# A two-layer hybrid mixer on eight cores: attention lags, pooling edges, merge order, layer-norm sums and the rotary product are changed together

### What does this kernel compute?

```python
# A: latent attention, 8 heads, 128 + 64 (rotary) wide
q = (rms_norm(q_a) @ w_qb); q_pe = apply_rope(q_pe); k_pe = apply_rope(k_pe)
y_a = softmax(q k^T * scale) v * silu(g_a)
# B: y_b = b_gate * dwconv3(c_gate * x_conv) * silu(g_b)
# C: centred mean over 2/4/8/16 valid positions, minus the token
mean = (csg[:, hi] - csg[:, lo]) / (hi - lo)
y_c = einsum('blgc,gcd->blgd', mean - xf, pool_w) * pool_scale * silu(g_c)
# D: u = glu_a * sigmoid(glu_b)
u = silu(layer_norm(depthwise_conv31(u)));  y_d = u * silu(g_d)
outs = einsum('blic,icd->blid', stack([y_a, y_b, y_c, y_d]), w_bproj)
merged = sum(sigmoid(merge_logits) * outs, axis=2)
x = x + gate * (merged @ w_out)      # shift, scale, gate = silu(cond) @ w_ada + b_ada
```

### What does the change do?

- Attention: scores run two items ahead, transposes come two steps and value products three steps after their item.
- Pooling: the interior is scaled by a constant, the 8 positions at each edge by a table held in SBUF; the pooling weight is loaded as four pieces, one for each channel group; the gate of branch C is projected later than its input, into one buffer.
- Merge: the branches come in the order A, B, D, C; only the product of C waits for all branches.
- Layer norm: VectorE adds up values and squares chunk by chunk; two matmuls for each half sum over partitions.
- Rotary: the plain and the swapped weight columns stand side by side, so one 128-wide product gives both halves.
- The modulation blocks of layer 1 are computed in pass (0, 0), before in pass (0, 1).

```diff
-        ADA_AT = {(0, 0): (0, range(8, 12)), (0, 1): (1, range(0, 12))}
+        ADA_STEPS = [(0, nb) for nb in range(8, 12)] + [(1, nb) for nb in range(12)]
...
 # PE, low_rank
+                            group(bk(b), [(wsw[:, c, h, :], qn_v(g, c, *sl)) for c in range(4)], key)
...
-                        if gs.GEN:
-                            key = (l, g, "qw_", h, th)
-                            b = claim(key, dve_tile, key)
-                            group(bk(b, parts=64), [(wsw[:, c, h, :], qn_v(g, c, *sl)) for c in range(4)], key)
...
 # PE, attention
-                for i in range(n_it + 2):
-                    if i + 1 < n_it:
-                        scores(i + 1)
+                scores(1)
+                for i in range(n_it + 3):
+                    if 0 <= i - 3 < n_it:
+                        values(i - 3)
                     if 0 <= i - 2 < n_it:
-                        values(i - 2)
-                    if 0 <= i - 1 < n_it:
-                        turn(i - 1)
+                        turn(i - 2)
+                    if i + 2 < n_it:
+                        scores(i + 2)
...
 # PE, branch_d
+                b_units(l, g, 0, ("bg", "gb"))
                 for th in range(gs.NH):
...
-                    group(bk(b), [(ones, vv_v(g, c, *sl)) for c in range(8)], key)
+                    group(bk(b), [(ones, lsum_v(0, th))], key)
...
-                    group(bk(b), [(ones, lsq_v(c)) for c in range(8)], key)
+                    group(bk(b), [(ones, lsum_v(1, th))], key)
...
 # PE, branch_c
-                    n = wt(("poolw", l, g))
+                    n = wt(("poolw", l, g, gi))
...
-                        stage1(c + 2)
+                        stage1("xp", c + 2)
                     if c % 2 == 1:
+                        stage1("gc", c - 1)
+                        stage1("gc", c)
                         stage3(c // 2)
...
 # PE, merge
-                pe.wait_ge(dve_tile, (l, g, "ydone"))
...
-                        for i in range(4):
+                        for i in (0, 1, 3, 2):
...
+                            pe.wait_ge(dve_tile, (l, g, "ydone") if i == 2 else (l, g, "yb", 7))
...
 # ACT, branch_d, after each chunk's bias
+                        a.activation(out=lsq_v(n), in_=bk(bank_of[key]), func=AF.Square, bias=pcol(l, "dwb", c)).then_inc(*act_tile.up((l, g, "lsq", c, th)))
...
 # DVE
-            def rotate(b1, b2, c1, c2, out, key):
...
-                tt_(u, bk(b1, parts=64), c1, ALU.mult, key + ("u",))
-                tt_(v, bk(b2, parts=64), c2, ALU.mult, key + ("v",))
+            def rotate(b, table, out, key):
...
+                tt_(u, bk(b), table, ALU.mult, key + ("u",))
                 own()
-                tt_(out, u, v, ALU.add, key)
+                tt_(out, u[0:64], u[64:128], ALU.add, key)
...
-                for i in range(n_it + 2):
+                for i in range(n_it + 3):
...
-                    j = i - 2
+                    j = i - 3
...
+                def sums(c):
...
+                            tt_(s1, s1, vv_v(g, c, *sl), ALU.add, (l, g, "ls1", c, th))
+                            tt_(s2, s2, lsq_v(n), ALU.add, (l, g, "ls2", c, th))
...
 # DVE, branch_c
-                    tt_(tmp, padv(cur, gs, 0), sv(icb_v(gi, gs.T), gs), ALU.mult, (l, g, "ic", c))
...
-                    tt_(sv(pooled_v(g, gi, cc), gs), tmp, padv(A, gs, 0), ALU.subtract, (l, g, "pooled", c))
...
+                    d.scalar_tensor_tensor(out=out, in0=mid, scalar=0.5 / (1 << gi), in1=padv(A, gs, 0), op0=ALU.mult, op1=ALU.subtract).then_inc(
+                        *dve_tile.up((l, g, "pin", c)))
+                    for e in range(2):
+                        tt_(etmp_v(gs.nseq, e), mid[:, :, e * 248:e * 248 + 8], ict_v(gs.nseq, gi)[:, :, e * 8:e * 8 + 8], ALU.mult, (l, g, "pe", c, e))
+                    own()
+                    tt_(out[:, :, 0:8], etmp_v(gs.nseq, 0), padv(A, gs, 0)[:, :, 0:8], ALU.subtract, (l, g, "pl", c))
+                    tt_(out[:, :, 248:256], etmp_v(gs.nseq, 1), padv(A, gs, 0)[:, :, 248:256], ALU.subtract, (l, g, "pooled", c))
```

More of the change, by code:

```diff
@@ L134, in build_program @@
         d_x = [S(f"d_x{i}") for i in range(3)]
-        d_rope = [S(f"d_rope{i}") for i in range(4)]
+        d_rope = [S(f"d_rope{i}") for i in range(2)]
         d_mask = [S(f"d_mask{i}") for i in range(2)]
@@ L138, in build_program @@
         d_kvo = [S(f"d_kvo{i}") for i in range(8)]
-        d_invc = [S(f"d_invc{i}") for i in range(2)]
+        d_invc = S("d_invc")
         d_gbc = S("d_gbc")
@@ L282, in weight_source @@
             if kind == "poolw":
-                return pool_w[l], 2048
+                return pool_w[l][:, key[3] * 512:(key[3] + 1) * 512], 512
             if kind == "bp":
@@ L434, in low_rank @@
                             n += 1
-                        group(bk(b, parts=64), [(wqc(c, 1024 + h * 64, 1024 + h * 64 + 64), qn_v(g, c, *sl)) for c in range(4)], key)
-                        if gs.GEN:
-                            key = (l, g, "qw_", h, th)
-                            b = claim(key, dve_tile, key)
-                            group(bk(b, parts=64), [(wsw[:, c, h, :], qn_v(g, c, *sl)) for c in range(4)], key)
+                            group(bk(b, parts=64), [(wqc(c, 1024 + h * 64, 1024 + h * 64 + 64), qn_v(g, c, *sl)) for c in range(4)], key)
                 for q in range(3):
@@ L449, in low_rank @@
                 for th in range(gs.NH):
-                    proj(l, g, "kpe", 0, th, "dve", (l, g, "kpr", th), M=64)
-                    if gs.GEN:
-                        key = (l, g, "kpw", th)
+                    if not gs.GEN:
+                        proj(l, g, "kpe", 0, th, "dve", (l, g, "kpr", th), M=64)
+                    else:
+                        key = (l, g, "kpe", 0, th)
+                        w_last[wt(("kpe", l, g))] = key
                         pe.wait_ge(dve_tile, (l, g, "ksw"))
-                        b = claim(key, dve_tile, key)
+                        b = claim(key, dve_tile, (l, g, "kpr", th))
                         kw = ksw_v().rearrange("p (k d) -> p k d", k=16)
-                        group(bk(b, parts=64), [(kw[:, k, :], hT_v(g, k, th * 512, th * 512 + 512)) for k in range(16)], key)
+                        group(bk(b), [(kw[:, k, :], hT_v(g, k, th * 512, th * 512 + 512)) for k in range(16)], key)
                 if gs.GEN:
@@ L620, in stage3 @@
                             b = claim(key, dve_tile, key)
-                            group(bk(b), [(wv[:, gi * 2 + kc, dc * 128:(dc + 1) * 128], pooled_v(g, gi, kc, *sl)) for kc in range(2)], key)
+                            group(bk(b), [(wv[:, kc, dc * 128:(dc + 1) * 128], pooled_v(g, gi, kc, *sl)) for kc in range(2)], key)
                     w_last[n] = key
-                stage1(0)
-                stage1(1)
+                stage1("xp", 0)
+                stage1("xp", 1)
                 for c in range(8):
                     if c + 2 < 8:
-                        stage1(c + 2)
+                        stage1("xp", c + 2)
                     if c % 2 == 1:
+                        stage1("gc", c - 1)
+                        stage1("gc", c)
                         stage3(c // 2)
@@ L894, in branch_d @@
                 own()
-                act.wait_ge(pe_tile, (l, g, "cv", 7, gs.NH - 1))
+                b_gate(l, g, 0)
                 for th in range(gs.NH):
[L897 to L900, removed]
                     act.wait_ge(pe_tile, (l, g, "l1", th))
@@ L904, in branch_d, with b_gate @@
                     a.activation(out=rstd_v(th), in_=rstd_v(th), func=AF.Sqrt, bias=epsT[:], scale=1.0).then_inc(*act_tile.up((l, g, "sd", th)))
+            def b_gate(l, g, c):
+                if c >= 2:
+                    act.wait_ge(dve_tile, (l, g, "yb", c - 2))
+                for th in range(GS[g].NH):
+                    evict(bgs_v(c, th * 512, th * 512 + 512), (l, g, "bg", c, th))
             def ln_apply(l, g, c):
@@ L922, in branch_b @@
                     ln_apply(l, g, c)
[L923 to L926, removed]
+                    if c >= 1:
+                        b_gate(l, g, c)
                     for th in range(gs.NH):
@@ L944, in stage1, with stage2 @@
                         evict(hv_pad(bufA_o(c), gs, th), (l, g, "xp", c, th), sp_in=True)
[L945 to L948, removed]
+                def stage2(gi):
+                    if gi >= 1:
+                        act.wait_ge(dve_tile, (l, g, "pw", gi * 2 - 1, gs.NH - 1))
+                    for cc in range(2):
+                        for th in range(gs.NH):
+                            evict(gcs_v(g, cc, th * 512, th * 512 + 512), (l, g, "gc", gi * 2 + cc, th), AF.Silu)
                 def hv_pad(off, gs_, th):
@@ L966, in merge @@
                 n = 0
-                act.wait_ge(dve_tile, (l, g, "ydone"))
                 for j in range(16):
                     for th in range(gs.NH):
-                        for i in range(4):
```

(53 more changed lines are left out.)

118 lines of the change are left out of this document (54 added, 64 removed).

### What does the profiler show before the change?

The page is one execution under the profiler, slowest core; times in us unless marked ns, Lnnn a source line. Parts: engine busy times, 40 slices in busy tenths (PEclk is TensorE's granted clock), DMA queues, the critical chain, the costliest instruction groups (busy, mean ns, idle before and its releaser), DMA issues.

```text
span 6197.9 us, 67683 instructions; the slowest of 8 cores (6160.2 to 6197.9 us)
## 1 busy us (share of the span) xinstructions
PE 5421.2 (87%) x25100; PEld 2476.8 (40%) x25100; DVE 2146.3 (35%) x3302; ACT 1581.6 (26%) x2927; POOL 484.0 (8%) x920
## 2 busy tenths in 40 slices
PE   5786899979999878898978768999799999789897
PEld 2333344434444433333433334444344444334343
DVE  1435344432222332342235353434322224344222
ACT  2235442111111224311141454421111112371011
POOL 1000000000000001111100000000000000001110
PEclk7899999989999978999989999999899999799998
DMA  9220432435444957799983202234244457478888
GB/s 186 56 46 1 69 64 49 85 51 82 77 72 77 196 92 119 117 152 153 153 194 71 41 1 41 42 62 85 55 82 77 72 110 175 94 169 136 145 152 192
DMA packets 175361, 603.27 MB, mean 97 GB/s; under 512 B 19824, under 2 KB 23792, under 8 KB 168248
## 3 DMA queue, kind: packets, MB, share of 16 engines
q0 software_dynamic: 131904, 479.26, 46.7%
q1 hardware_dynamic: 43136, 119.67, 6.2%
HBM read 1036.34 MB, written 41.71 MB: 174 GB/s over the span
## 4 chain that ended last, share of the span: by engine, by line
PE 78%; DVE 7%; ACT 6%; DMA 5%; issue 4%; SPq 0%; DVEq 0%; POOL 0%; ACTq 0%; POOLq 0%
PE psum L348 74%; DVE smax L1215 2%; DMA arena<-w_ada 2%; DMA arena<-scr 1%; ACT arena L853 1%; DVE psum L1282 1%; DVE arena L1028 1%; ACT arena L876 1%; DMA arena<-w_bproj 1%; ACT arena L841 1%; PE psum L530 1%; PE psum L370 1%; DVE arena L1240 1%; PE psum L388 1%; PE psum L520 1%
## 5 line engine op out<-in xcount | busy, mean ns | idle before, releaser
L348 PE MATMUL psum<-arena 128*128 128x512 bf16 (+1 forms) x21552 | 4754.6, 383 | 240.4 <-DVE arena L1028 79.1
L348 PEld LDWEIGHTS psum<-arena 128*128 128x128 bf16 (+1 forms) x21552 | 2115.6, 99 | 2864.1 <-issue 417.6
L1028 DVE TENSOR_TENSOR arena<-psum,arena 128x512 f32<-128x512 f32 (+4 forms) x736 | 496.5, 678 | 2699.6 <-PE psum L348 2398.4
L715 ACT ACTIVATE arena<-psum 128x512 f32<-128x512 f32 (+2 forms) x794 | 461.8, 591 | 2439.8 <-PE psum L348 2409.8
L1028 DVE TENSOR_TENSOR arena<-arena 128x512 f32<-128x512 f32 (+9 forms) x778 | 591.4, 772 | 189.1 <-PE psum L348 74.9
L704 POOL DMA_DIRECT2D arena<-w_in x600 | 317.3, 530 | 3441.3 <-PE psum L348 2907.1
L1282 DVE SCALAR_TENSOR_TENSOR psum<-arena,pv,psum 128x512 f32<-128x512 f32 x336 | 253.6, 755 | 258.0 <-PE psum L348 222.5
L530 PE MATMUL psum<-identb,arena 128*128 128x128 bf16 x1408 | 128.7, 241 | 238.8 <-ACT arena L853 143.1
L1215 DVE TENSOR_REDUCE smax<-psum 128x1 f32<-128x1280 f32 (+1 forms) x192 | 216.9, 1131 | 192.8 <-PE psum L520 136.1
L841 ACT ACTIVATE arena<-psum,smax 128x1280 bf16<-128x1280 f32 (+1 forms) x192 | 200.1, 1042 | 306.0 <-DVE smax L1215 237.5
L876 ACT ACTIVATE arena<-identb,pv 128x128 bf16<-128x128 bf16 x768 | 227.3, 389 | 0.0
(11 more groups left out here) (92 smaller groups left out, 1472.6 us busy)
## 6 DMA issues: line engine op xcount, KB each, us to landing
arena<-w_in POOLq DMA_DIRECT2D x600, 512.0 KB, 6.9
arena<-w_bproj POOLq DMA_DIRECT2D x128, 512.0 KB, 6.9
arena<-w_ada POOLq DMA_DIRECT2D x96, 512.0 KB, 12.2
arena<-w_out POOLq DMA_DIRECT2D x64, 512.0 KB, 7.6
scr<-arena SPq DMA_DIRECT2D x96, 256.0 KB, 9.3
arena<-scr SPq DMA_DIRECT2D x24, 1024.0 KB, 13.8
arena<-x SPq DMA_DIRECT2D x12, 1024.0 KB, 12.6
arena<-x SPq DMA_DIRECT2D x48, 256.0 KB, 13.6
```

The lines of the kernel that those rows point to most:

```text
L348: ins = t.matmul(out, lhsT=a, rhs=b, start=(i == 0), stop=(i == len(pairs) - 1))
L715: a.activation(out=out, in_=bk(bank_of[key], 0, n, parts), func=func, scale=scale).then_inc(*act_tile.up(done or key))
L1028: d.tensor_tensor(out=out, in0=x, in1=y, op=op).then_inc(*dve_tile.up(key))
```

### How long did it take before?

| | before |
|---|---|
| time, median of 3 executions (lowest, highest) | 6642.47 us (6190.76, 6765.6) |
| profiled execution: its time | 6199.01 us |
| profiled execution: span of the slowest core | 6197.9 us (cores 6160.2 to 6197.9) |
| PE busy | 5421.2 us, 87%, 25100 instructions |
| VectorE (DVE) busy | 2146.3 us, 35% |
| ScalarE (ACT) busy | 1581.6 us, 26% |
| chain that ended last | PE 78%, DVE 7%, ACT 6%, DMA 5%, issue 4% |
| granted TensorE clock, mean | 0.937 to 0.940 |

### What was predicted before the run?

The prediction took TensorE, busy for 87% of the span, to set the end; its terms, 120 + 100 + 52 + 35 + 25 = 332 us off 6199, less 25 for new waits, gave 5890 us, range 5790 to 6010.

### Did it help?

The kernel now needs 4.0% less time.

The changed kernel takes 0.9603 of the time of the kernel before, with a 95% interval of 0.955 to 0.9657: it is faster by 4.0%. Its profiled execution took 5949.68 us against 6199.01 us, 249 us less; another took 5931.52 us.

What follows compares the result with a forecast made beforehand.

Steps and rivals of the forecast that it cites:

- the 25 us taken back for new waits: Whole kernel: 25 us subtracted from the summed gain of 332 us for waits the change might newly create.
- The merge, 120 us forecast: Head of the merges: split pooling weights free the ring slot, three branches run ahead of the pooled one; about 120 us gone.
- The modulation blocks, 25 us of gain forecast: Modulation weights moved to the long pass: spare perhaps 25 of the 47.5 us of waits.
- Attention, 100 us forecast: Attention: longer lags take value products partly out of the chain; about 40 us per long attention, 10 per short, 100 in all.
- the strongest way to the other side: Attention grows by a fifth, transposes held behind waiting scores; single buffering of the pooled gate takes merge's gain; about 6210 us.
- Layer norm, 52 us forecast: Layer norm: 84 of 96 float32 products go, 37 us, and some 15 us of waiting for the squares.
- Rotary, 35 us forecast: Rotary: 192 half-wide products go, 45 us; added copies and the key product's wait give back about 10.

### Why was the prediction right in direction and too hopeful in size?

The forecast was 5890 us, 309 us less than the profiled execution's 6199.01; in the execution compared with it the change brought 249 us (5949.68 us; another execution took 5931.52). By the stages these are 111 us at the end of branch C, 67 in the attention, about 61 with the layer norm, 14 in the low-rank part and 4 in the merge itself, less about 9 for the moved modulation blocks. The two terms that fell short most are the modulation blocks, whose mechanism the prediction had wrong, and the attention, whose size it had wrong; the 25 us taken back for new waits did not cover them.

The main cause of the gain is that TensorE no longer stands still between the pooling branch and the merge. The end of branch C, up to the merge's first matmul, is 111 us shorter in the four passes, and the wait on the merge's weight w_bproj, 64.8 us before, is gone. With the pooling weight put back into one ring slot alone, the kernel took 6030 to 6034 us, about 92 us more, and the wait on w_bproj stood at 107.0 us. With the gate projections of branch C put back beside their inputs (and the wait for all branches at the head of the merge) it took 5982.17 us, about 42 us more, and the wait for the last pooled input rose from 4.7 to 18.6 us at the first merge. (Together these two are more than 111 us: in the new order the one slot costs more than it did before.)

**The merge, 120 us forecast, 111 measured: the size right, half of the reason wrong.** The prediction named the slot of the weight ring that the pooling weight holds, rightly, and as the second reason that the merge products of three branches run ahead of the pooled one; that half of the size came right by another cause is luck. They need not: the pooled branch's last product is written 1.1 to 1.5 us after the merge has begun, and with TensorE's wait for all branches put back at the merge's head the kernel took 5935 to 5945 us, no more than without. Even in the kernel before, that product was written 12.6 to 17.1 us ahead of the merge's first matmul, which waited for the weight. What covers VectorE's pooling work is the gate projections: between the last input of branch C and its last products now stand eight groups of 16 matmuls in a long pass, 8 x 16 x 0.216 = 27.6 us, where two stood before.

**The modulation blocks, 25 us of gain forecast, about 9 us of loss by the two traces: the step that failed.** The prediction moved the twelve blocks of layer 1 from the short pass (0, 1) to the long pass (0, 0) and saw them only through their loads; the round trip to VectorE that most of them make it put at nothing. The loads were waited for 47.5 us before and 41.6 after. The cost was elsewhere. Of the twelve blocks that moved, eight end in transposes of a row to which VectorE must first add the bias, and TensorE reaches the transposes while VectorE is still at the taps (the part of branch D's convolution that it computes) of the chunk before. VectorE's timeline of the changed kernel in pass (0, 0), around the end of a block's products (start, us):

```profile
806.64 5.91 DVE L1289 SCALAR_TENSOR_TENSOR psum<-arena,pv,psum 128x512 f32<-128x512 f32 x7 [0.17 <-PE psum L369]
812.65 2.69 DVE L1036 TENSOR_TENSOR arena<-arena 128x512 f32<-128x512 f32 x4
815.26 0.67 DVE L1036 TENSOR_TENSOR arena<-psum,arena 2x512 f32<-2x512 f32 x1
```

and TensorE's (the block's 16 products, the transposes, what follows):

```profile
805.58 3.61 PE L369 MATMUL psum<-arena,cond_b 128*2 128x512 bf16 x16
816.08 1.83 PE L376 MATMUL psum<-cst,arena 2*128 2x2 f32 x8 [6.88 <-DVE arena L1036]
817.84 12.41 PE L347 MATMUL psum<-arena 128*128 128x512 bf16 x43
```

Seven taps (5.91 us), then four of the running sums that this same change has put on VectorE (2.69 us), then the bias add (0.67 us): the block's products end at 809.2, the transposes start at 816.08, TensorE stands still for 6.88 us between them, and 144 matmuls that do not read the row stand behind. In the long pass VectorE has twice the elements of the short one in its queue: the eight waits sum to 52.3 us there, and to 23.7 us in the short pass before. With the transposes moved behind the next projection groups the kernel took 5860 to 5868 us, about 75 us less; with the modulation put back into the short pass, 5920 and 5934 us, about 13 us less than the changed kernel and not 25 us more. The Trainium skill, on its page "PSUM — Partial Sum Buffer", section "Engine vs sequencer instructions", says that matmuls start and complete in program order. The trace agrees: the matmuls behind the transposes start at 817.84, when the transposes are through.

The clock came on top. Chunks of branch D behind the first of these waits, and the chunks before it up to its end, windows of the changed kernel with the granted clock after the POOL column:

```profile
817.00:955.00 138.00, 117.36 (x510) 53.42 (x510) 46.58 (x69) 47.32 (x109) 11.10 (x21) 0.90 0.50 81
676.00:817.00 141.00, 134.12 (x615) 58.31 (x613) 47.46 (x70) 59.72 (x136) 16.88 (x32) 0.98 0.72 116
```

In narrower windows the granted clock is 1.00 from 676 to 809 us, 0.50 from 813.7 to 823.8, 1.00 from 824.0 to 857.9 and 0.50 from 858.1 to 868.2: with each of these waits, in which TensorE did nothing, it fell for a while. The Trainium skill, "TensorE: Matmul & The Clock Gate", section "What's actually happening", tells of one clock for an idle array, 1.2 GHz, and one for a busy one, 2.4 GHz; the 0.50 and 1.00 of these windows are these two levels. With the transposes moved the granted clock was 1.00 from 795 to 960 us. Behind a wait 144 matmuls took 34.19 us on the chain; without one, in the chunks before, 31.23 us:

```profile
774.42 31.23 PE psum L347 x144
817.91 34.19 PE psum L347 x144
```

**Attention, 100 us forecast, 67 measured (64 with the lags alone put back, and the kernel about 70 us slower).** The prediction was that a longer lag takes value products and transposes out of a chain through all engines, and that came: the 228.7 us of waits on the transposes fell to 38.7. The size was off in the long passes, 16 and 19 us each instead of 40. What was named as the strongest way to the other side took its share: scores two items ahead must wait for the exponential of the item whose banks they take, and TensorE waits there for 150.6 us where before it waited 12.8 us. The scores take six of the eight banks in two buffers; that a third buffer would win the rest was not tried. The two short attentions gave 16 us each, more than the 10 forecast.

**Layer norm, 52 us forecast, about 61 measured, by a wrong price and a wrong count of waits.** The prediction took 84 float32 products away at 7.12/16 = 0.445 us each, 37 us, and 15 us of waiting for the squares. But the 16 are records, and this trace has two records for each float32 product (264 in all for the 132 that the program issues at this size). So 84 fewer products are 168 records, 75 us, not 37; TensorE's busy time on them fell from 139.6 to 60.3 us. The 15 us of waiting should have come on top. What arrived is 16.6 + 13.8 us in the two passes of layer 1, twice that for both layers if layer 0 gained as much: some of the gain is idle time now. That the sum came near the forecast is therefore luck. In the long pass of layer 1 the layer-norm sums and branch B took 253.5 us with 251.6 of TensorE busy before, and 240.2 with 228.1 now: TensorE waits there 9.6 us for a copy of ScalarE's that stands, on the chain, behind VectorE's variance and reciprocal (3.36 us for the reciprocal of a half). This term was not tested alone, and the change also puts two projection blocks of branch B ahead of these sums, whose share is not known.

**Rotary, 35 us forecast, about 33 measured on the cores whose clock did not fall: right.** The prediction took 192 half-wide products away at 0.237 us, 45 us, less 10 for added copies and waits. Counted off in the traces, 128 of them are query products, on which TensorE's busy time fell from 46.7 to 33.5 and from 46.7 to 29.2 us in the two long passes, and 64 are key products, from 16.9 to 10.4 and from 16.8 to 8.4: 46 us in all. The wait for the copied key weights rose from 9.7 to 18.7 us. On the cores whose records are complete, the low-rank part and the gate of A took 659 to 667 us in the four passes before; they take 625 to 631 on four cores of the changed kernel, but 652 on two others. The slowest core, which sets the time, is one of these two; its granted clock was 0.81 from 250 to 294 and from 333 to 410 us, where the core shown of the kernel before had 1.00, and so the stages there show 14 us. Why the clock fell there is open, and this term was not tested alone.

### What carries over to other kernels?

A wait that the code names costs little if what it waits for is nearly done by then (here 8.3 us in four merges); before the wait is removed or defended, look at when its event falls in the new order. A ring of eleven load slots turns a buffer that is held long into a late load eleven places on, and freeing that one buffer can be worth more than a reordering (here 92 us against 42). Where TensorE sends something to another engine and needs the answer, put other work between the two, as much as the other engine's queue can hold in front of it; and when such a round trip is moved, price it by the queue it will meet there.

### What did the runs show of the hardware that was not expected?

A float32 product of 128 x 128 by 512 leaves two records in TensorE's trace, of 0.445 us from start to start, 0.89 us a product, where a bf16 product goes at 666.28/3080 = 0.216 us: about four times. And in the short attentions TensorE ran at a mean granted clock of 0.52 and 0.54, near the lower of its two levels, over the whole stage, and of 0.53 and 0.52 before; it was busy for 32 of 54 us. That the stage became shorter, 53.8 us instead of 69.9, did not lift the clock.
